# Convolution products dealt unevenly to the attention steps, and projection products issued in the last ones

### What does this kernel compute?

```python
def hybrid_mixer(h, w_in, cmp_pos, cmp_w1, cmp_b1, cmp_w2, cmp_b2, conv_w, w_o):
    z = h @ w_in
    q, kc, vc, ks, vs, kw, vw, gates, u, bg, cg = jnp.split(z, offsets, axis=-1)
    ...
    o_cmp, p_cmp = cmp_attention(q, kc_c, vc_c)
    idx = select_blocks(p_cmp, s_len)
    o_sel = sel_attention(q, kv(ks), kv(vs), idx)
    o_win = win_attention(q, kv(kw), kv(vw))
    o_attn = g[0] * o_cmp + g[1] * o_sel + g[2] * o_win
    ...
    o_conv = short_conv(u, bg, cg, conv_w)
    return jnp.concatenate([o_attn, o_conv], axis=-1) @ w_o
```

### Which lines change?

The 240 matmuls are dealt 20 to step 0, 7 to each of steps 1 to 8, 8 to each of 9 to 24, and 9 to each of 25 to 28. The splits of the four convolution outputs follow the chunks: the high part two steps after the chunk that ends it, the low part three (before: both in the same step, 26 to 29). They are stored in free columns of the weight buffers, since the input is still being read. The first five units (three matmuls each) of the output projection are issued in steps 30 to 33, behind the transposes and the value product of the step; the projection's first item uses banks 0 and 1 for this.

```diff
-DENSE = 10
+DEALT = (20,) + (7,) * 8 + (8,) * 16 + (9,) * 4
...
+        EARLY = ((30, 0, 1), (31, 1, 2), (32, 2, 3), (33, 3, 5))
+
+        def conv_part(w, c):
+
+            return w[:, c // 2, ITEM + (c % 2) * S:ITEM + (c % 2 + 1) * S]
...
-            return ((q - 2) * 24 + 23) // DENSE if q >= 2 else -1
-
-        def pe_mixer(pe, l):
+            if q < 2:
+                return -1
+            return min(s for s in range(len(DEALT)) if sum(DEALT[:s + 1]) >= (q - 1) * 24)
+
+        def pe_mixer(pe, l, mixed_early):
...
-                for x in range(s * DENSE, min((s + 1) * DENSE, 240)):
+                for x in range(sum(DEALT[:s]), sum(DEALT[:s + 1])):
                     conv(2 + x // 24, x % 24, x % 24 + 1)
...
+                mixed_early(l + 1, s)
...
-                if 26 <= s < 30:
-                    act.wait_ge(item_done, nb + 6)
-                    act.wait_ge(v_conv, 4 * l + s - 25)
-                    nc.scalar.copy(xh[:, 4 + s - 26], cy[:, s - 26]).then_inc(x_hi, 1)
+                for c in range(4):
+                    if s == chunk_end(8 + c) + 2:
+                        act.wait_ge(v_conv, 4 * l + c + 1)
+                        nc.scalar.copy(conv_part(wh, c), cy[:, c]).then_inc(x_hi, 1)
...
-                if 26 <= s < 30:
-                    c = s - 26
-                    dve.wait_ge(x_hi, base + c + 1)
-                    nc.vector.tensor_tensor(xl[:, 4 + c], cy[:, c], xh[:, 4 + c].bitcast(F32), ALU.subtract).then_inc(x_lo, 1)
+                for c in range(4):
+                    if s == chunk_end(8 + c) + 3:
+                        dve.wait_ge(x_hi, base + c + 1)
+                        nc.vector.tensor_tensor(conv_part(wl, c), cy[:, c], conv_part(wh, c).bitcast(F32), ALU.subtract).then_inc(x_lo, 1)
...
-                    add_to_x(n, n % 2, j, ALPHA, 1.0)
+                    add_to_x(n, j % 2, j, ALPHA, 1.0)
...
+            first_units = [(m, i, k) for i, k in enumerate(MIXED_ORDER) for m in range(2)]
+
+            def mixed_early(l, s):
+
+                n = first[f"out{l}"]
+                if s == EARLY[0][0]:
+                    pe.wait_ge(lo_ready, n + 1)
+                    pe.wait_ge(evac_done, n)
+                for at, a, b in EARLY:
+                    if s == at:
+                        mixed_products(l, n, first_units[a:b])
...
+                    if j == 0:
+                        mixed_products(l, n, first_units[EARLY[-1][2]:]).then_inc(item_done, 1)
+                        continue
                     wait_item(n)
```

More of the change, by code:

```diff
@@ L2371, in columns, with mixed_products @@
                 item_loop(pe, first[stage], count, step, peel_first=True)
-            def mixed_columns(l, norm):
-                def step(n, slot, half, j):
-                    wait_item(n)
[L2377 to L2383, removed]
-                            norm_middle(norm)
[L2385 to L2391, removed]
+            def mixed_products(l, n, units):
+                slot, bank = n % 2, 4 * ((n - first[f"out{l}"]) % 2)
+                for m, i, k in units:
+                    if n == first[f"out{l}"] and m == 0:
+                        if k >= 4:
+                            pe.wait_ge(x_lo, split_base[f"mixed{l}"] + i + 1)
+                        if k == 0:
+                            pe.wait_ge(o_lo, NT * l)
+                    hi_x, lo_x = (conv_part(wh, k - 4), conv_part(wl, k - 4)) if k >= 4 else (qh[:, k], ql[:, k])
+                    tile = slice((m * KD + k) * TILE, (m * KD + k + 1) * TILE)
+                    mm = split_product(ps[:, bank + m], wh[:, slot, tile], wl[:, slot, tile], hi_x, lo_x, i, KD - 1)
+                return mm
@@ new lines, in _ @@
+            first_units = [(m, i, k) for i, k in enumerate(MIXED_ORDER) for m in range(2)]
[7 more added lines that the diff above has]
+                        mixed_products(l, n, first_units[a:b])
+            def mixed_columns(l, norm):
+                for j in range(4):
+                    n = first[f"out{l}"] + j
+                    if j == 0:
+                        mixed_products(l, n, first_units[EARLY[-1][2]:]).then_inc(item_done, 1)
+                        continue
+                    wait_item(n)
+                    for m in range(2):
+                        order = [(m, i, k) for i, k in enumerate(MIXED_ORDER)]
+                        if j == 3 and m == 1:
+                            norm_middle(norm)
+                        mm = mixed_products(l, n, order)
@@ L2394, in step @@
                         norm_end(norm, n)
-                for j in range(4):
-                    n = first[f"out{l}"] + j
-                    step(n, n % 2, n // 2, j)
             def tokens(n, width):
@@ L2434, in _ @@
             tokens(first["tok1"], 280)
-            pe_mixer(pe, 0)
+            pe_mixer(pe, 0, mixed_early)
             mixed_columns(1, "ln1_0")
@@ L2439, in _ @@
             tokens(first["tok2"], 280)
-            pe_mixer(pe, 1)
+            pe_mixer(pe, 1, mixed_early)
             mixed_columns(2, "ln1_1")
```

### Where does the old version spend its time?

How to read it: one execution, slowest core, us unless ns; L and a number is a source line. 1 busy time by engine, 2 the same in 40 slices (tenths; PEclk the granted TensorE clock), 3 DMA queues, 4 the chain that set the end, 5 groups by cost and what they waited for, 6 DMA issues and landing times.

```text
span 2637.4 us, 37964 instructions
## 1 busy us (share of the span) xinstructions
PE 2490.1 (94%) x15190; PEld 2017.2 (76%) x15190; DVE 1393.3 (53%) x2043; ACT 1031.7 (39%) x1402; POOL 189.7 (7%) x136
## 2 busy tenths in 40 slices
PE   8999999998999999999899999988988999999993
PEld 6888888776788887877668888777765888888882
DVE  5433445565443345466453323356655666666666
ACT  4222234334322223345442212233553555566552
POOL 1000010000000002200130000220002000000000
PEclk9999999999999999999999999999998999999997
DMA  4222222101222221321112322222113577777773
GB/s 151 103 104 80 108 102 100 67 28 47 95 103 104 80 108 68 108 95 49 48 64 96 112 80 103 88 88 100 49 39 154 214 268 268 275 281 273 272 270 139
DMA packets 50752, 328.36 MB, mean 124 GB/s; under 512 B 5857, under 2 KB 5985, under 8 KB 19169
## 3 DMA queue, kind: packets, MB, share of 16 engines
q1 hardware_dynamic: 45184, 310.60, 32.0%
q0 software_dynamic: 4032, 13.88, 1.5%
q10 hardware_dynamic: 1440, 2.57, 0.3%
HBM read 317.58 MB, written 9.44 MB: 124 GB/s over the span
## 4 chain that ended last, share of the span: by engine, by line
PE 83%; DVE 8%; ACT 3%; DMA 3%; issue 2%; POOL 0%; DVEq 0%; ACTq 0%; POOLq 0%; SPq 0%
PE ps L2301 16%; PE ps L2303 16%; PE ps L2302 16%; PE ps L912 5%; PE ps L1521 2%; PE ps L1505 2%; PE ps L1522 2%; PE ps L1523 2%; DMA expert_rows<-y_tail,sidx 2%; PE ps L1560 2%; PE ps L417 1%; PE ps L1547 1%; PE ps L1561 1%; PE ps L1562 1%; PE ps L967 1%
## 5 line engine op out<-in xcount | busy, mean ns | idle before, releaser
L2301 PE MATMUL ps<-xh,wh 128*128 128x512 f32 x1344 | 532.7, 396 | 39.3 <-DVE xl L2157 14.0
L2302 PE MATMUL ps<-xl,wh 128*128 128x512 f32 x1344 | 528.5, 393 | 0.0
L2303 PE MATMUL ps<-xh,wl 128*128 128x512 f32 x1344 | 528.2, 393 | 0.0
L1892 DVE TENSOR_TENSOR wl<-raw,wh 128x2048 fp32r<-128x2048 f32 (+3 forms) x137 | 331.0, 2416 | 144.8 <-ACT wh L1887 144.8
L1887 ACT CAST wh<-raw 128x2048 fp32r<-128x2048 f32 (+3 forms) x137 | 270.2, 1972 | 325.6 <-PE ps L2303 291.3
L1748 DVE TENSOR_TENSOR wml<-raw_m,wmh 128x2048 fp32r<-128x2048 f32 (+1 forms) x146 | 307.1, 2113 | 162.7 <-ACT wmh L1607 161.3
L2301 PEld LDWEIGHTS ps<-xh,wh 128*128 128x128 f32 x1344 | 255.8, 190 | 100.1 <-issue 23.4
L1607 ACT CAST wmh<-raw_m 128x2048 fp32r<-128x2048 f32 (+1 forms) x146 | 258.7, 1773 | 187.0 <-PE ps L1505 113.7
L2302 PEld LDWEIGHTS ps<-xl,wh 128*128 128x128 f32 x1344 | 256.1, 191 | 54.2 <-issue 1.0
L2303 PEld LDWEIGHTS ps<-xh,wl 128*128 128x128 f32 x1344 | 255.7, 190 | 54.3
L2301 PE MATMUL ps<-ah,wh 128*128 128x512 f32 x528 | 206.2, 391 | 0.0
(11 more groups left out here) (379 smaller groups left out, 3945.6 us busy)
## 6 DMA issues: line engine op xcount, KB each, us to landing
raw_m<-in_moe SPq DMA_DIRECT2D x104, 1024.0 KB, 5.2
raw<-in_ffn_up SPq DMA_DIRECT2D x65, 1024.0 KB, 4.8
raw_m<-in_moe SPq DMA_DIRECT2D x32, 768.0 KB, 4.6
raw<-in_in SPq DMA_DIRECT2D x20, 1024.0 KB, 4.8
raw<-in_ffn_down SPq DMA_DIRECT2D x12, 1536.0 KB, 6.5
raw<-in_ffn_down SPq DMA_DIRECT2D x12, 1280.0 KB, 5.3
raw<-in_cmp SPq DMA_DIRECT2D x8, 1024.0 KB, 4.7
raw<-in_out SPq DMA_DIRECT2D x8, 1024.0 KB, 4.8
```

What stands on the lines that cost most here:

```text
L1892: nc.vector.tensor_tensor(wl[:, slot, 0:size], raw[:, slot, 0:size], wh[:, slot, 0:size].bitcast(F32), ALU.subtract).then_inc(lo_ready, 1)
L2301: nc.tensor.matmul(dst, hi_w, hi_x, start=(k == 0), stop=False)
L2302: nc.tensor.matmul(dst, hi_w, lo_x, start=False, stop=False)
L2303: return nc.tensor.matmul(dst, lo_w, hi_x, start=False, stop=(k == last_k))
```

### How fast was the old version?

| what | us |
|---|---|
| time, median of 3 (2636.57 to 2639.19) | 2637.42 |
| the profiled execution: its time | 2639.29 |
| its span | 2637.4 |
| TensorE busy in it | 2490.1 (94%) |
| VectorE busy | 1393.3 (53%) |
| ScalarE busy | 1031.7 (39%) |
| the 576 convolution matmuls of the two mixers (L912), share of the chain that ended last | 5.4% |

### What happened to the run time?

The edit hardly moved the run time (-0.45%).

The changed kernel took 2625.07 us (median of 5 runs, 2623.59 to 2627.44) against 2637.32 us for the kernel before in the same session: a ratio of 0.9955, with a 95% interval of 0.9944 to 0.9966. That is 12 us less.

The account below looks back on a forecast made before the run. TensorE was taken to set the pace in steps 1 to 23 and to wait at either end. Up to 12.2 us per mixer, less about 2.5 and 2, left 7.7, 15.4 for two: 2622 us, range 2614 to 2631.

Parts of the forecast that it names:

- main step: Steps 24 to 28, each mixer: forty-four products (11 us) moved there from steps 1 to 23 fill TensorE's idle time.
- early projection products: Steps 30 to 33, each mixer: five projection units, 15 products, about 3.5 us, fill idle time and low clock.
- new waiting: Steps 1 to 8: products shrink by 6 us, VectorE leaves only 3.5, so about 2.5 us lost per mixer.
- the last drain: Transpose, copy and product at the end of the attention steps stay, costing about 2 us per mixer.
- The first wait: Ahead of step 1: ten more products in step 0 fill 2.1 us idle; sparing the slow start returns 1.5.
- The way to a slower kernel: Steps 1 to 23 held by VectorE and ScalarE, late steps growing by 11 us: 2645 us; chance of slower 0.04.

### Why was the prediction right in its number and wrong in its main step?

**Time and direction.** The forecast was 2622 us, within 2614 to 2631, and faster; the measured time is 2625.07 us. The forecast gain was 15.4 us, the measured one 12. That the sum came out near is in part luck: a gain that was not in it stood in for one that did not come.

**What made the kernel faster.** Mainly two things. The first is that the splits of the convolution outputs (into a high part by ScalarE and a low part by VectorE) left the late attention loop: that alone, with ten products a step and no early projection products, took the time to 0.9974 of before, 6.9 us less. In the kernel before, one late step ran masking (VectorE), exponentials, copies and high part (ScalarE), low part and next masking (VectorE), 4.37 us; without the splits, two such steps took 6.79 us. In the traces the late steps account for about 4.1 of the 6.5 us that the two mixers gained by this; the rest is clock, 1.6 us of it in the transposes and the value product at the end of mixer 2, and whether the splits caused that is not shown. The second is that twenty products in step 0 fill the wait ahead of step 1: added to the new splits it gave 0.9956, another 4.7 us (3.5 in the traces) and as much as the whole change (0.9955); with ten in step 0 the whole change fell back to 0.9978. By the traces the late products and the early projection products add 1.4 us for the two mixers to these two.

**The step that failed.** It was forecast that 44 products moved into steps 24 to 28 would fill the idle time there, with the projection units about 8.6 us per mixer. That, less new waiting and the last drain, stood in the sum with 4.1 us per mixer; the traces show 0.7, from the projection products alone. The products moved late gained nothing: with twenty in step 0, ten a step up to step 22 and everything else as changed, the kernel took 0.9954 of the time before, the change itself 0.9955. The idle time of TensorE in the late steps was real (2.0 and 5.0 us in two stretches), but part of it came from the splits in the loop and goes with them (in the same 38 us of late steps TensorE idled 7.8 us before and 5.9 us with the new splits alone). What products put there could save is lost at both ends. Without early projection products, the kernel with products moved late had left out 52 of them by the end of step 22, 13.0 us of work, but was only 8.4 us ahead of the kernel with ten a step, and up to step 29 it then took 8.8 us longer. The last two splits also came back into steps 28 to 31, since a product dealt late ends its chunk late.

**The splits were not priced at all.** The diff showed them moved and set a step apart, and the chain of waits before showed them between exponential and masking in each late step. I read that loop as fixed and counted only TensorE's idle time in it. That is the term missing from the sum, 6.9 us for two mixers by the times, clock included.

**The first wait.** Forecast: 2.1 us of idle time filled and 1.5 us of slow first products spared, 3.6 us per mixer. The wait was filled, but the sum was too large: 2.4 us per mixer (4.7 for two) added to the new splits, 3.0 (6.1 for two) taken from the whole change, and 1.8 and 2.0 in the traces. The granted clock of the 30 us behind step 0 was 1.00 with twenty products, 0.90 to 0.95 with ten, as hoped; but added to the new splits this hardly shortened the early steps, as TensorE then idled 1.6 us in that stretch instead of 0.4: the masking of step 10 in mixer 2 started 44.41 us behind the compressed scores, against 44.55 with ten. What was gained is the ten products that late steps no longer had.

**New waiting in steps 1 to 8.** Forecast: about 2.5 us per mixer, VectorE holding. The cause was right, the size too small: with seven products a step TensorE idled 5.0 us in the 30.0 us behind step 0, and with ten 0.4 to 1.7 us, so 3.3 to 4.6 us are new.

**The early projection products.** Forecast: 3.5 us of work per mixer hidden. Where no product was late, they shortened the mixers by 1.3 us each in the traces, and the times, 0.9956 without and 0.9954 with them, can't tell it. On top of the late products they are worth 4.5 us, as they make up for what those lose.

**The way to a slower kernel** (steps 1 to 23 not shrinking, late steps growing by 11 us) came half true. The steps before the last shrank by less than the products taken out, and this ate the gain of moving products late but no more.

### What carries over to other kernels?

An idle engine in a loop over three engines is no free room until it is clear what the loop waits for: look first at which small operations stand on the chain between two turns of the loop, and move those out, before work is put into the holes. Where one engine makes a value and another uses it within the same step, the user's whole queue waits, as VectorE's masking did; here both parts in one late step cost 4.37 us from masking to masking, and moved earlier and a step apart they cost less. And work taken from a stretch shortens it only down to the next engine's busy time.

### What was not expected of the hardware?

The clock of TensorE followed the wait at step 0 closely. With ten products in step 0, TensorE waited about 2.1 us or more ahead of step 1. In all eight such stretches (four kernels, two mixers each), the 30 us behind it were granted 0.90 to 0.95; in all eight with twenty, 1.00. In step 0 itself twenty products did not keep the clock up: it was 0.76 there in five of those eight. In the kernel before, the ten products right behind the wait took 4.04 us and the next ten 2.50. The Trainium skill, in "TensorE: Matmul & The Clock Gate", section "What's actually happening", gives two levels, 1.2 and 2.4 GHz, with the lower as the resting state that activity lifts; the two durations fit that, with some of the ten at either level. Filling the late holes was not needed for the clock in this case: with TensorE idle for 3.5 of 21.0 us, the drain (the last transposes, copies and value product) of the kernel with the new splits alone kept 1.00, while that of the change without its early projection products, idle for 4.5 us, fell to 0.92 in mixer 2 and stayed at 1.00 in mixer 3:

```profile
1264.40:1285.40 21.00, 16.54 (x125) 10.71 (x121) 10.80 (x32) 10.62 (x25) 0.00 (x0) 0.92 0.00 1
...
1934.20:1955.20 21.00, 16.54 (x135) 10.90 (x132) 11.18 (x33) 11.56 (x27) 0.00 (x0) 1.00 0.01 2
```

The same instructions with the same idle time had either clock, and mixer 2 was 2.2 us longer than mixer 3, where the kernel before has 1.2. No run here shows what decides between them.
